# A scan and two attentions of a two-layer block, run one after the other or woven into one written order per engine

**Profiler page.** How to read it: one execution, slowest core, us unless ns; L and a number is a source line. 1 busy time by engine, 2 the same in 40 slices (tenths; PEclk the granted TensorE clock), 3 DMA queues, 4 the chain that set the end, 5 groups by cost and what they waited for, 6 DMA issues and landing times.

```text
span 2624.6 us, 37562 instructions
## 1 busy us (share of the span) xinstructions
PE 2528.7 (96%) x15408; PEld 2037.2 (78%) x15408; DVE 1100.8 (42%) x1767; ACT 1037.7 (40%) x1654; POOL 1075.0 (41%) x582
## 2 busy tenths in 40 slices
PE   8999999999998999997998899999999989999999
PEld 6888877788886788885767678888877767788887
DVE  4666131314333566504385634442036664344410
ACT  4223142516333322224444744443245365544421
POOL 3444444343444444443433234444433323344443
PEclk9999999999999999998999899999999999999999
DMA  5555433130332455522220023333332201233332
GB/s 193 193 193 190 145 130 128 61 101 27 97 102 86 161 192 193 179 97 95 88 80 20 1 73 98 98 97 96 100 117 85 65 4 33 81 97 96 95 97 90
DMA packets 78298, 273.80 MB, mean 104 GB/s; under 512 B 8752, under 2 KB 9520, under 8 KB 78000
## 3 DMA queue, kind: packets, MB, share of 16 engines
q1 hardware_dynamic: 78128, 271.40, 31.5%
HBM read 269.27 MB, written 2.10 MB: 103 GB/s over the span
## 4 chain that ended last, share of the span: by engine, by line
PE 92%; DVE 4%; ACT 3%; issue 1%; POOL 0%; DMA 0%; SPq 0%; DVEq 0%; ACTq 0%; POOLq 0%
PE bank L245 25%; PE bank L246 25%; PE bank L247 25%; PE bank L2142 3%; PE bank L1655 2%; PE bank L892 1%; PE bank L894 1%; PE bank L893 1%; PE bank L2165 1%; PE bank L560 1%; PE bank L1511 1%; PE bank L794 1%; PE bank L547 1%; PE bank L531 1%; PE bank L796 1%
## 5 line engine op out<-in xcount | busy, mean ns | idle before, releaser
L229 POOL TENSOR_TENSOR w_lo<-raw,w_hi 128x1024 fp32r<-128x1024 f32 (+2 forms) x406 | 946.6, 2332 | 1295.5 <-PE bank L247 1014.6
L245 PE MATMUL bank<-h_hi,w_hi 128*128 128x512 f32 x2112 | 838.9, 397 | 33.7 <-DVE h_lo L382 16.3
L246 PE MATMUL bank<-h_lo,w_hi 128*128 128x512 f32 x2112 | 828.7, 392 | 0.0
L247 PE MATMUL bank<-h_hi,w_lo 128*128 128x512 f32 x2112 | 828.1, 392 | 0.0
L220 ACT ACTIVATE w_hi<-raw 128x1024 fp32r<-128x1024 f32 x408 | 426.5, 1052 | 531.1 <-PE bank L247 433.9
L245 PEld LDWEIGHTS bank<-h_hi,w_hi 128*128 128x128 f32 x2112 | 399.6, 189 | 140.8 <-issue 44.8
L247 PEld LDWEIGHTS bank<-h_hi,w_lo 128*128 128x128 f32 x2112 | 400.4, 190 | 84.3
L246 PEld LDWEIGHTS bank<-h_lo,w_hi 128*128 128x128 f32 x2112 | 400.9, 190 | 80.1 <-issue 0.5
L247 PE MATMUL bank<-hidden_hi,w_lo 128*128 128x512 f32 x704 | 274.0, 389 | 0.0
L245 PE MATMUL bank<-hidden_hi,w_hi 128*128 128x512 f32 x704 | 274.0, 389 | 0.0
L246 PE MATMUL bank<-hidden_lo,w_hi 128*128 128x512 f32 x704 | 274.0, 389 | 0.0
(11 more groups left out here) (419 smaller groups left out, 2738.4 us busy)
## 6 DMA issues: line engine op xcount, KB each, us to landing
ada<-in_ada SPq DMA_DIRECT2D x96, 512.0 KB, 3.6
raw<-in_ff_up SPq DMA_DIRECT2D x88, 512.0 KB, 5.9
raw<-in_l.ff_up SPq DMA_DIRECT2D x88, 512.0 KB, 3.5
raw<-in_l_fm SPq DMA_DIRECT2D x36, 512.0 KB, 3.5
raw<-in_ff_down SPq DMA_DIRECT2D x32, 512.0 KB, 4.4
raw<-in_l.ff_down SPq DMA_DIRECT2D x32, 512.0 KB, 3.5
raw<-in_l_wo SPq DMA_DIRECT2D x16, 512.0 KB, 3.6
raw<-in_ff_down SPq DMA_DIRECT2D x16, 384.0 KB, 3.0
```

Source lines behind the costliest of these rows:

```text
L229: pool.tensor_tensor(self.wlo[lo][:, 0:kt * P], self.raw[slot][:, 0:kt * P], self.whi[slot][:, 0:kt * P].bitcast(F32), ALU.subtract).then_ ...
L245: pe.matmul(bank[:, :], wh[:, b], hi[:, k, :], start=first, stop=False)
L246: pe.matmul(bank[:, :], wh[:, b], lo[:, k, :], start=False, stop=False)
L247: return pe.matmul(bank[:, :], wl[:, b], hi[:, k, :], start=False, stop=last)
```

**Old kernel.**

- time, median of 3 runs: 2625.88 us
- time of the profiled execution: 2626.37 us
- its span: 2624.6 us
- PE busy: 2528.7 us (96%)
- DVE, ACT, POOL busy: 1100.8, 1037.7, 1075.0 us
- chain that ended last, by engine: PE 92%, DVE 4%, ACT 3%, issue 1%
- mean granted clock of TensorE: 0.981

**Task.**

```python
def _rwkv7_scan(r, w, k, v, kk, b):          # 4 heads of 64: "the scan"
    def step(state, inp):
        r_t, w_t, k_t, v_t, kk_t, b_t = inp
        sa = jnp.einsum('bhvk,bhk->bhv', state, -kk_t)
        state = (state * w_t[:, :, None, :]
                 + sa[..., None] * b_t[:, :, None, :]
                 + v_t[..., None] * k_t[:, :, None, :])
        return state, jnp.einsum('bhvk,bhk->bhv', state, r_t)
...
def _diff_attention(q1, q2, k1, k2, v, lam):  # units "df": two softmaxes per head, block-causal
    ...
        p1 = jax.nn.softmax(jnp.where(mask, s1, NEG_INF), axis=-1)
        p2 = jax.nn.softmax(jnp.where(mask, s2, NEG_INF), axis=-1)
        return jnp.einsum('bhqk,bhkd->bhqd', (p1 - lam * p2).astype(v.dtype), v)
```

**Patch.**

`mix_pe`, `mix_act`, `mix_dve` and `mix_pool` are gone. Their operations stand inside `rw_pe`, `rw_act`, `rw_dve` and `rw_pool`, one by one, in one written order per engine: df units 0 to 6 lie among the products and steps of the scan, and from the scan's end on the order of the rest is written out too. The loop counted by `n` is gone. The order of the units, their PSUM banks (now in the table `SCAN`, another for each use) and the homes of their buffers differ: the score rows `rows` lie in the tiles of the raw and high weights (`raw0` to `raw2`, `w_hi0`, `w_hi1`), so SyncE waits for the last transposes before it loads chunk 2 of `w_out`. The statistics of the gated mix (`bn_stats`, `bn_aggr`, a Sqrt) stand in the projection. Some copies of the scan go from ScalarE to VectorE (`T2_1`, `T2_0`, `TT0`, `TT1` and part of `T3`). The arithmetic is the same.

```diff
+        mc.need(act, "sg.stat")
+        act.activation(self.block.bn[:, :, 0:1], self.block.bn[:, :, 7:8], ACT.Sqrt, bias=mc.eps).then_inc(*m.mark("act", "sg.std"))
...
+        mc.need(dve, "sg.gelu")
+        bn = self.block.bn
+        for n in range(NT):
+            dve.bn_stats(bn[:, n, 0:6], v[:, n, 256:512]).then_inc(*m.mark("dve", "vector"))
+        dve.wait_ge(*m.mine("dve"))
+        for n in range(NT):
+            dve.bn_aggr(bn[:, n, 6:8], bn[:, n, 0:6]).then_inc(*m.mark("dve", "sg.stat"))
...
-SCAN = {"A0": (0, 1), "AC0": (2, 3), "tr_b0": (4,), "tr_b1": (0,), "AC1": (1, 5), "tr_n0": (0,), "A1": (4, 6), "tr_k0":
-        (7,), "tr_n1": (0,), "BD0": (6, 3), "sqb11": (7, 4), "BD1": (0, 2), "sqb10": (6, 7), "sqa11": (3, 4), "tr_k1": (7,),
...
-        "PS11": (3,), "SR11": (4,), "Y1": (1, 5)}
+SCAN = {"A1": (0, 1), "tr_k1": (2,), "BD0": (4, 5), "tr_k0": (2,), "A0": (0, 1), "AC0": (3, 6), "BD1": (5, 2), "S0": (0,
+        1, 4, 7), "tr_n0": (6,), "sqb10": (3, 7), "tr_b0": (1,), "tr_b1": (0,), "AC1": (3, 6), "tr_v0": (5,), "sqa10": (0, 2),
...
+        (5,), "t13.0": (4,), "t14.0": (1,), "x2": (2,), "v13": (4,), "t14.1": (3,), "t15.0": (1,), "t15.1": (5,), "x3": (6,),
+        "v15": (5,), "v14": (3,)}
...
-        self.rows = [at(f"rows{i}", [P, 2, 2, T], base + 2 + 4 * i) for i in range(3)]
-        self.probs = [mc.alias(f"probs{i}_2", [P, 2, T], F32, mc.places[n]) for i, n in enumerate(("w_lo1", "tmp4"))]
-        self.OF = at("fx_out", [P, 2, T], 4)
-        self.OA = mc.alias("products_and_factors", [P, 2, 2 * P], F32, mc.places["tmp7"])
-        self.DO = at("df_out", [P, 2, T], base + 14)
-        self.units = [(kind, p, t) for kind in ("df", "fx") for p in range(2) for t in (range(NT) if p == 0 else reversed(range(NT)))]
+        homes = [mc.places[n] for n in ("raw0", "w_hi0", "raw2")]
+        self.rows = [mc.alias(f"rows{i}", [P, 2, 2, w], F32, homes[i]) for i, w in enumerate((T, 3 * P, 2 * P))]
+        self.fx_rows = [mc.alias(f"fx_rows{i}", [P, 2, T], F32, homes[i]) for i in range(3)]
+        self.probs = [mc.alias("probs0_2", [P, 2, T], F32, mc.places["w_lo1"]), at("probs1_2", [P, 2, T], 4)]
+        self.OF = at("fx_out", [P, 2, T], 7)
+        self.MX = at("mixed", [P, 2, T], 9)
+        self.OA = mc.alias("products_and_factors", [P, 2, 2 * P], F32, mc.places["w_hi0"] + 3 * T * 4)
+        self.DO = at("df_out", [P, 2, T], base + 2)
+        self.units = [("df", n // 4, t) for n, t in enumerate((0, 2, 1, 3, 2, 1, 3, 0))] + [
+            ("fx", p, t) for p in range(2) for t in (range(NT) if p == 0 else reversed(range(NT)))]
 
...
-                mc.sp_stream(sp, self.s_o, ins, l)
+                mc.sp_stream(sp, self.s_o, ins, l, each=lambda j: mc.need(sp, "mx.t14.0", "mx.t14.1", "mx.t15.0", "mx.t15.1") if j == 1 else None)
...
             self.rw_pool(pool)
-            self.mix_pool(pool)
...
-            self.rw_dve(dve)
-
-            self.mix_dve(dve)
+            self.rw_dve(dve, l)
...
+        pj, U = self.pj, self.units
+        def scores(n):
+            kind, p, t = U[n]
+            q, wd = slice(t * P, t * P + P), (t + 1) * P
+            out = lambda r: bank(f"S{n}", r)[:, 0:wd]
+            if kind == "df":
+                for r in range(4):
+                    a = slice(32 * r, 32 * r + 32)
+                    x = mm(out(r), pj[a, 9 + p, q], pj[a, 7 + p, 0:wd])
+            else:
+                for par in range(2):
+                    mm(out(par), pj[halves[par], 13 + p, q], pj[halves[par], 11 + p, 0:wd], stop=False)
+                for par in range(2):
+                    x = mm(out(par), self.pick[0:8, 2 * p + par, :], self.FR[0:8, 0:wd], start=False)
+            x.then_inc(*m.mark("pe", f"mx.S{n}"))
+        def turned_rows(n, par):
+            rows = self.rows[n % 3][:, par, 0, :] if U[n][0] == "df" else self.fx_rows[n % 3][:, par, :]
+            for i in range(U[n][2] + 1):
+                x = pe.transpose(bank(f"t{n}.{par}")[:, i * P:i * P + P], rows[:, i * P:i * P + P], mc.ident[:, :])
+            x.then_inc(*m.mark("pe", f"mx.t{n}.{par}"))
+        def values(n):
+            kind, p, t = U[n]
+            col = (0 if kind == "df" else 512) + p * P
+            out = bank(f"v{n}")
+            for ch in range(t + 1):
+                for par in range(2):
+                    mm(out[halves[par], 0:P], self.v3[:, ch, col + par * HD:col + par * HD + HD],
+                       self.probs[n % 2][:, par, ch * P:ch * P + P], start=ch == 0, stop=ch == t)
+            for par in range(2):
+                f = mc.lows[:, 8 + n % 4 * 2 + par:9 + n % 4 * 2 + par] if kind == "df" else mc.inv[:, n % 4 * 4 + par:n % 4 * 4 + par + 1]
+                x = mm(out[halves[par], P:2 * P], f.to_broadcast([P, HD]), mc.ident[:, :])
+            x.then_inc(*m.mark("pe", f"mx.v{n}"))
+        def gated(k):
+            for n in range(NT):
+                for par in range(2):
...
+
+        need("l.pc.out0", "l.pc.out1", "rw.kp1", "rw.bc1")
+        to_pairs("A1", H(self.KK, 1), H(self.A, 1))
+        need("l.pc.out2", "rw.kw1")
+        turned("tr_k1", self.kw[:, 1, :])
+        need("l.pc.out4", "l.pc.out5", "rw.kc0", "rw.rt0")
+        to_pairs("BD0", H(self.kc, 0), W(self.KR, 0), P)
+        need("rw.kw0", "rw.tok_k1")
+        turned("tr_k0", self.kw[:, 0, :])
+        need("rw.kp0", "rw.bc0", "rw.N1.0")
         to_pairs("A0", H(self.KK, 0), H(self.A, 0))
-        need("l.pc.out2", "l.pc.out3", "rw.rt0")
+        need("l.pc.out3", "fxp.n2")
         to_pairs("AC0", H(self.A, 0), W(self.KR, 0), P)
-        need("l.pc.out4", "rw.bw0")
+        need("rw.kc1", "rw.rt1", "rw.DTr0.1", "rw.tok_k0")
+        to_pairs("BD1", H(self.kc, 1), W(self.KR, 1), P)
+        need("fxp.n3", "rw.N0.0")
+        scores(0)
+        need("rw.ATraw0.1")
+        turned("tr_n0", self.NT[:, 0, :])
+        need("rw.ATraw0.0", "mx.z0.3")
+        to_heads("sqb10", (K(self.N, 0), K(self.NT, 0)))
+        need("rw.bw0", "mx.z0.1")
         turned("tr_b0", self.bw[:, 0, :])
...
+        need("mx.w1.0", "rw.bmv0.1")
+        turned_rows(1, 0)
+        need("rw.bmv1.1")
         to_heads("OT11", (K(self.O64, 1), K(self.TM, 1)))
-        need("rw.T40.0")
+        need("mx.w1.1", "rw.bmv0.0")
+        turned_rows(1, 1)
+        need("rw.T40.0", "rw.TT4r1")
+        scores(3)
+        need("mx.pt1.1")
+        to_heads("OT10", (K(self.O64, 0), K(self.TM, 0)))
+        need("mx.f1")
+        values(1)
+        need("rw.U10.1", "mx.z3.3")
+        scores(4)
+        need("mx.z3.1")
         turned("TT40", self.TM[:, 0, :])
-        need("rw.TT4r1")
-        turned("tr_v1", self.pj[:, 5, :])
-        need("rw.U11.0")
-        to_heads("OT10", (K(self.O64, 0), K(self.TM, 0)))
+        need("mx.z3.2")
+        in_place("mg11", H(self.U, 1), H(self.TT, 1))
...
-        readout(7, 0)
-        readout(6, 1)
+        need("rw.S70", "mx.pt6.1")
+        scores(7)
+        need("mx.pt6.0", "mx.f6")
+        values(6)
         need("rw.S71")
         readout(7, 1)
+        need("fxp.n0", "fxp.n1", "fxp.n2", "fxp.n3", "mx.z7.0")
+        scores(8)
+        readout(7, 0)
+        need("mx.z7.2")
+        gated(1)
+        need("mx.oa6", "mx.z8.0")
+        scores(9)
+        need("rw.y_raw0", "mx.e8.1")
+        turned_rows(8, 1)
+        mean(1)
+        need("mx.z9.1")
+        turned_rows(7, 0)
+        need("mx.pt8.1")
+        mean(0)
...
+        turned_rows(13, 0)
+        turned_rows(14, 0)
+        spread(2)
+        need("mx.pt13.0")
+        values(13)
+        need("mx.y0")
+        turned_rows(14, 1)
+        need("mx.pt14.0")
+        turned_rows(15, 0)
+        turned_rows(15, 1)
+        spread(3)
+        need("mx.pt15.1", "mx.pt15.0")
+        values(15)
+        values(14)
...
+        def exps(n, r):
+            kind, p, t = U[n]
+            par, c = divmod(r, 2) if kind == "df" else (r, 0)
+            s = n % 4 * 4 + r
+            z = self.rows[n % 3][:, par, c, 0:(t + 1) * P] if kind == "df" else self.fx_rows[n % 3][:, par, 0:(t + 1) * P]
+            act.activation(z, z, ACT.Exp, bias=mc.negmax[:, s:s + 1], scale=-1.0,
+                           accum_out=mc.sums[:, s:s + 1]).then_inc(*m.mark("act", f"mx.e{n}.{r}"))
...
-        need("rw.sqb11")
-        put(half(self.MT, 1, 0), cut("sqb11", 0), "rw.MT1.0")
-        put(half(self.MT, 1, 1), cut("sqb11", 1), "rw.MT1.1")
+        need("mx.z0.3")
+        exps(0, 3)
+        need("mx.z0.1")
+        exps(0, 1)
         need("rw.sqb10")
         put(half(self.MT, 0, 1), cut("sqb10", 1), "rw.MT0.1")
         put(half(self.MT, 0, 0), cut("sqb10", 0), "rw.MT0.0")
+        need("mx.z0.0")
+        exps(0, 0)
+        need("mx.z0.2")
+        exps(0, 2)
...
+        def masked(n, r):
+            kind, p, t = U[n]
+            wd, s = (t + 1) * P, n % 4 * 4 + r
+            if n == 0 and r == 0:
+                dve.wait_ge(mc.lo_made, self.s_c.number(0, 5, l) + PRIME + 1)
+            if n == 2 and r == 0:
```

(318 more changed lines are left out.)

944 lines of the change are left out of this document (509 added, 435 removed), and 18 rows, old and new, of the table SCAN.

**After the run.** The kernel now needs 1.3% less time.

The changed kernel takes 2590.63 us (median of 4 runs, 2588.81 to 2593.17) against 2624.96 us for the kernel before, run beside it: a ratio of 0.9868, with a 95% interval of 0.9851 to 0.9885. That is 34.3 us less. The profiled spans differ by 36.6 us.

The account below looks back on a forecast made before the run. The prediction took TensorE to bound the kernel. About 14 us of idle time and about 8 us of the clock's loss were to come back, so 2626 - 22 = 2604 us, with a range of 2589 to 2619 us.

Parts of the forecast that it names:

- TensorE for the limit once the work is woven: Both halves of a layer: VectorE and ScalarE have about 74 and 76 us of work against about 111 us of PE.
- Idle time back, 14 us: Between projection and w_out, both layers: 50 to 60% of PE's 26.2 us idle time comes back, about 14 us.
- Half of the clock's loss back, 8 us: Mixing halves, clock 0.88 and 0.87: a bit under half of about 17 us lost comes back, about 8 us.
- the condition that PE is the limit there throughout: Mixing halves: the low clock costs about 17 us of full speed only if PE is the limit throughout.
- dependent steps of the scan: TensorE waits of 4.3 us, put down to the scan's dependent steps and named among the waits to be filled.
- the deviations: A TensorE wait of 1.1 us, put down to the deviations and named among the waits to be filled.
- TensorE's wait for rows copied by ScalarE: TensorE's wait for ScalarE's copies of the turned rows, 4.4 us, named among the waits to be filled.
- No cost where none was expected: Moving w_out's third chunk behind the last transposes should cost nothing, since two chunks are ready before it.

**Why the prediction was right, and where its sum was not.**

**The main cause.** Scan and df units load the engines differently, and the weave lets each fill what the other leaves. Run one after the other, the scan left VectorE and ScalarE idle for nearly half of its 47.8 us (busy 26.5 and 25.5), and the df units then needed them nearly throughout (busy 25.2 and 24.4 us of 28.4), while TensorE ran at a granted clock of 0.82. Woven into one order, scan and df units take 64.4 and 67.8 us in the two layers instead of 76.2 and 76.0, and the rest of the mixture 31.7 instead of 40.6 and 40.4 us. That the freed banks, the buffers and the written order behind the scan are not the cause is shown by a kernel that kept those and ran the scan first: 2622.57 us against 2626.58 us of the kernel before, 4 us of the 34. It still spent 27.5 us from the first df to the first fx scores, with TensorE busy for only 17.8 of them. Some 30 us are left for the weave, together with the scan's own new order and the copies moved to VectorE, which no run took away alone. Moving the statistics into the projection was worth nothing that shows (2626.17 us).

**The direction and the bound were right, the size was near the edge.** The forecast was 2604 us, 22 us less, and 34.3 us less were measured: 2590.63 us, only 1.6 us inside the fast end of the range of 2589 to 2619 us. The forecast took TensorE for the limit once the work is woven, from about 74 us of VectorE's and 76 us of ScalarE's work a layer against 111 us of TensorE's. The changed kernel bears it out: with VectorE's and ScalarE's work in the df units cut down and TensorE's left as it is, its stretches between projection and `w_out` took 195.3 us instead of 195.6 (2589.41 us in all), while the same cut took 8.7 us from the kernel before.

**Idle time back, 14 us.** This term, put at 50 to 60% of the idle time, was nearly right: 16.6 us came back over both layers, from 26.2 to 9.6.

**Half of the clock's loss back, 8 us.** This term was too small: by the rows the loss fell by 14.7 us, from 16.7 to 2.0. And it was counted as time that can be had back by itself, which holds behind the df units and is doubtful in them. The forecast had set the condition that PE is the limit there throughout. In the df units' piece of the kernel before (28.4 us) the rows speak on both sides. The chain that ended last there lies on TensorE (L2142, L2165) for 75%:

```profile
by line: PE bank L2142 56.1%; PE bank L2165 18.7%; DVE rows L2306 6.4%; ACT rows L2235 5.8%; ACT L2235 4.5%; DVE y L2316 4.2%; DVE rows L2285 1.8%; DVE lows L2294 1.5%; DVE inv L2290 1.0%; issue 0.4%; DVE negmax L2306 0.2%
```

But VectorE, busy 25.2 of the 28.4 us, shows no wait for the slow TensorE there. Its one wait is for ScalarE (total, times, longest):

```profile
DVE inv L2290 <- ACT rows L2235: 2.7, 3, 1.3
```

Busy time and this wait fill 27.9 of the 28.4 us, so VectorE had next to nothing to give. In the kernel before with VectorE's and ScalarE's work in the df units cut and TensorE's kept, the piece took 25.0 us in layer one at a clock of 0.93 and 24.7 us in layer two at 0.86: the lower clock made it no longer. With filler matmuls in the pauses of the kernel before, the clock rose from 0.82 to 0.94 and 0.88, and the piece still lasted 27.3 and 28.4 us, of which the 11 filler matmuls took about 1.6, an estimate from the 0.74 us that 5 of them took. What the low clock alone cost in the df units is therefore not settled; behind them a clock of 1.00 did buy time, 37.4 instead of 40.6 and 40.4 us. In all, a better clock without the weave showed 3 to 4 us a layer, less than the 8.4 us that the rows charge to it. So the terms for idle time and for the clock are not two gains that simply add up; in the changed kernel both losses shrank together.

The rows of the kernel before show how the clock goes with the pauses (the same columns, in steps of 2 us):

```profile
1446.00:1448.00 2.00, 1.94 (x10) 0.83 (x8) 2.00 (x8) 2.00 (x9) 0.00 (x0) 1.00 0.00 0
1448.00:1450.00 2.00, 0.93 (x3) 0.57 (x4) 1.97 (x10) 1.54 (x4) 0.32 (x1) 1.00 0.00 0
1450.00:1452.00 2.00, 2.00 (x7) 1.12 (x6) 1.74 (x6) 2.00 (x9) 0.00 (x0) 0.68 0.00 0
1452.00:1454.00 2.00, 2.00 (x7) 0.71 (x4) 1.88 (x7) 1.19 (x6) 0.32 (x1) 0.50 0.00 0
...
1492.00:1494.00 2.00, 0.03 (x2) 0.00 (x0) 1.97 (x8) 1.36 (x4) 0.00 (x0) 1.00 0.00 0
1494.00:1496.00 2.00, 0.90 (x5) 0.94 (x6) 0.94 (x6) 2.00 (x8) 0.70 (x2) 0.77 0.00 0
1496.00:1498.00 2.00, 2.00 (x11) 1.44 (x9) 0.69 (x1) 0.88 (x4) 0.17 (x1) 0.50 0.00 0
```

Twice TensorE pauses and the clock falls to 0.50, the lower of its two levels (1.2 of 2.4 GHz). The Trainium skill's page "TensorE: Matmul & The Clock Gate", section "What's actually happening", says that the low level is the default and that activity lifts it, and the runs with filler matmuls agree (0.94 and 0.88 instead of 0.82). Not every pause of about 1 us is followed by a fall, though. The same kernel kept a clock of 1.00 here:

```profile
1504.40:1506.40 2.00, 0.76 (x14) 0.52 (x10) 1.97 (x9) 1.54 (x7) 0.00 (x0) 1.00 0.00 0
1506.40:1508.40 2.00, 1.95 (x30) 1.81 (x32) 1.77 (x4) 1.53 (x5) 1.47 (x2) 1.00 0.00 0
```

What else decides it is open. A slow TensorE shows as fully busy in such rows (2.00 of 2.00 us at 0.50), so busy time alone does not tell which engine is short; up to 1454 us VectorE is busy for 1.74 to 2.00 us of each step as well.

**A term that was missing, 6.3 us.** What is left of the two stretches without idle time and low clock fell as well, from 190.3 to 184.0 us. Matmul ends are modelled, and short gaps between a chain's small matmuls count as busy; which part of the 6.3 us that is was not tried.

**Two names that were wrong.** The forecast told the 4.3 us called issue as dependent steps of the scan. The word stands for a pause in which the engine waited for nothing that the profile shows. They lay in the long runs of 64x64 matmuls, and fell to 0.2 us in layer one and 1.6 us in layer two. Why is open; no run separates it. The 1.1 us told as the deviations is a wait for the squares of the df outputs (L2253); it is gone as well.

**The written order hides ScalarE's table loads.** The forecast named TensorE's wait for rows copied by ScalarE (4.4 us, one of them 3.1) as one to be filled, and it was. Leaving the square root out, and with it two loads of 1.28 us, cut it to 1.6 us and the kernel before to 2621.2 us (against 2626.58). The changed kernel runs the same two loads with TensorE busy all the way.

**No cost where none was expected.** The third chunk of `w_out` is loaded only behind the last transposes. In the first 10 us behind the mixture TensorE is busy throughout (1490 to 1500 us: 10.00 of 10), with the loads at 212 GB/s; the 10 us behind it in layer two are as full.

**What to carry to other kernels.**

Compare the other engines' busy time in neighbouring stages, not their share of the whole: where one stage leaves VectorE and ScalarE nearly half idle and the next fills them to nearly 90%, weaving the two can be worth far more (some 30 us here) than better banks and a better order without it (4 us). Before counting a low clock as lost time, look whether another engine is full in the same rows and whether it waits for TensorE; if it is full and shows no such wait, curing the clock alone may buy little. When a wait stems from a fixed cost such as a table load, put enough ready work before the dependent one in the written order.

**What the runs showed of the hardware.**

- A switch of ScalarE's table took 1.28 us and nothing more that shows: the instruction before the load ended at 1474.83 us, the load began at 1474.85 us and the square root at 1476.14 us. The Trainium skill's page "ScalarE: Activation LUTs", section "What ACT_TABLE_LOAD costs", gives the same 1283 ns and adds a drain of about 1380 ns; here the measurement decides, and it shows no such drain.
- The clock could fall behind a pause of about 1 us of TensorE (0.93 us busy from 1448 to 1450 us, then 0.68 and 0.50), and in the same kernel stay at 1.00 behind a longer one (0.76 us busy of 2 from 1504.4 us). In layer two of the changed kernel one pause of 1.35 us at about 2103 us, called issue, was followed by 0.59 and 0.56 from 2106 to 2110 us, in steps of 2 us; this, and 1.8 us more idle time, is why that layer took 99.5 us and the first 96.1.
